# Diagonal blocks for the expert adds: from VectorE to ScalarE

## What was changed

ScalarE builds the diagonal blocks in place of VectorE, at the same places in the list of stages. VectorE built a quarter with one multiply of 512 columns, for all four rows; ScalarE makes one scaled copy of 128 columns for each row that TensorE adds, and leaves out the others. The semaphore is raised once for each quarter, as before. Both rings and the choice of who adds which row are the same.

```diff
+def pe_rows(j, q):
+    return [k for k in range(QUARTER * q, QUARTER * q + QUARTER) if adder(j, k) == "pe"]
...
         @block.scalar
...
+            def make_diag(j, q):
+                t = ITEMS[j][1]
+                m = 4 * j + q
+                act.wait_ge(*amounts_done.after(j))
+                if m >= ND:
+                    act.wait_ge(*added["pe"].after(steps[QUARTER * (m - ND + 1) - 1]))
+                where = spread if t == SAMPLE else ident
+                for k in pe_rows(j, q):
+                    last = act.activation(diag[:, m % ND, k % QUARTER, 0:ROWS[t]], where[:, 0:ROWS[t]], ACT.Copy,
+                                          scale=amount[:, j % 2, k:k + 1])
+                last.then_inc(diag_made.sem, 1)
...
                         act.activation(act_hid[:, (j - 1) % 2, :], hid[:, (j - 1) % 2, :], ACT.Gelu)\
                             .then_inc(gelu_done.sem, 1)
+                    if 0 < j <= ITEM_COUNT and k == 1:
+                        make_diag(j - 1, 0)
+                    elif 0 < j <= ITEM_COUNT and k % QUARTER == 3 and k < TOPK - 1:
+                        make_diag(j - 1, k // QUARTER + 1)
...
         @block.vector
...
-            def make_diag(j, q):
-                if j < 0:
-                    return
-                t = ITEMS[j][1]
-                m = 4 * j + q
-                if m >= ND:
-                    dve.wait_ge(*added["pe"].after(steps[QUARTER * (m - ND + 1) - 1]))
-                full = [P, QUARTER, ROWS[t]]
-                where = spread if t == SAMPLE else ident
-                dve.tensor_tensor(diag[:, m % ND, :, 0:ROWS[t]], where[:, :].unsqueeze(1).to_broadcast(full),
-                                  amount[:, j % 2, QUARTER * q:QUARTER * q + QUARTER].unsqueeze(2).to_broadcast(full),
-                                  ALU.mult).then_inc(diag_made.sem, 1)
...
                         if k == 1:
                             make_amounts(j - 1)
-                            make_diag(j - 1, 0)
-                        elif k % QUARTER == 3 and k < TOPK - 1:
-                            make_diag(j - 1, k // QUARTER + 1)
```

More of the change, by code:

```diff
@@ L675, in encoder @@
         amounts_done = Signal(sem("amounts_done"), range(ITEM_COUNT))
-        diag_made = Signal(sem("diag_made"), [(j, q) for j in range(ITEM_COUNT) for q in range(4)])
+        diag_made = Signal(sem("diag_made"), [(j, q) for j in range(ITEM_COUNT) for q in range(4)
+                                              if pe_rows(j, q)])
         added = {who: Signal(sem(f"added_by_{who}"), [x for x in steps if adder(*x) == who])
```

## What the kernel has to compute

```python
def peer_tokens(xb, w_q, sub_keys, u_tab, v_tab):
    ...
    g = jax.nn.softmax(sc, axis=-1)
    u_sel = jnp.take(u_tab, idx, axis=0)
    hid = jnp.einsum('td,thkd->thk', xb, u_sel).astype(jnp.float32)
    a = (g * jax.nn.gelu(hid, approximate=False)).astype(xb.dtype)
    return jnp.einsum('thk,thkd->td', a, jnp.take(v_tab, idx, axis=0))
```

## Where the time went without the edit

| | before |
|---|---|
| time, median of 3 | 3,679.85 us (3,676.45 to 3,691.97) |
| profiled execution | 3,697.63 us, span 3,695.9 us |
| TensorE / VectorE / ScalarE / GpSimd busy | 2,759.7 / 2,754.7 / 864.4 / 2,285.6 us |
| mean rate from and to HBM | 342 GB/s |
| granted clock of TensorE, mean | 0.854 |
| diagonal builds on VectorE | 256 of 128x512 and 16 of 128x128 |
| row adds on VectorE (line 1255) | 364 of 1,088, the other 724 on TensorE |

### One profiled run, no edit

The page is one execution under the profiler, slowest core; times in us unless marked ns, Lnnn a source line. Parts: engine busy times, 40 slices in busy tenths (PEclk is TensorE's granted clock), DMA queues, the critical chain, the costliest instruction groups (busy, mean ns, idle before and its releaser), DMA issues.

```text
span 3695.9 us, 27603 instructions
## 1 busy us (share of the span) xinstructions
PE 2759.7 (75%) x7340; PEld 1297.5 (35%) x7340; DVE 2754.7 (75%) x6521; ACT 864.4 (23%) x1543; POOL 2285.6 (62%) x2198
## 2 busy tenths in 40 slices
PE   8646768988776777877867789888777776765667
PEld 4423424453422333443522234453432332221212
DVE  0277797688798888678887987877898878877661
ACT  3403212663110013244100142552200102200012
POOL 0055566567566666667766677757766666777761
PEclk9768789988888888988888889979888887877779
DMA  5289998989899999999999999989999999999992
GB/s 198 87 317 341 350 366 336 340 309 342 305 324 353 359 381 404 414 382 354 394 349 356 369 399 381 411 293 337 354 355 353 348 365 364 412 401 374 357 378 94
DMA packets 330258, 1266.54 MB, mean 343 GB/s; under 512 B 38068, under 2 KB 39092, under 8 KB 323448
## 3 DMA queue, kind: packets, MB, share of 16 engines
q0 software_dynamic: 313344, 1140.99, 82.1%
q1 hardware_dynamic: 16760, 123.79, 8.4%
HBM read 1256.96 MB, written 6.82 MB: 342 GB/s over the span
## 4 chain that ended last, share of the span: by engine, by line
DVE 35%; PE 27%; issue 14%; POOL 9%; another core or an unknown queue 6%; DMA 5%; ACT 4%; ACTq 0%; DVEq 0%; SPq 0%; POOLq 0%
DVE urows L1218 12%; PE bank L1470 8%; PE experts L1497 8%; POOL urows L833 4%; POOL vrows L833 4%; PE bank L1480 3%; DMA urows<-in_peer_u,idx 3%; DMA vrows<-in_peer_v,idx 3%; DVE h L1255 2%; PE att_out L1470 2%; DVE work L1114 2%; DVE diag L1244 2%; DVE part L1180 1%; DVE work L1174 1%
## 5 line engine op out<-in xcount | busy, mean ns | idle before, releaser
L1497 PE MATMUL experts<-vrows,diag 128*128 128x512 f32 (+1 forms) x2896 | 1559.1, 690 | 570.1 <-DVE diag L1244 272.7
L833 POOL DMA_INDIRECT urows<-in_peer_u,idx x1024 | 1087.6, 1062 | 695.0 <-issue 257.3
L1218 DVE CUSTOM_DVE_ANT_0 urows<-urows,query 128x1024 f32<-128x1024 f32 x1088 | 1311.2, 1210 | 241.2 <-DMA urows<-in_peer_u,idx 153.1
L833 POOL DMA_INDIRECT vrows<-in_peer_v,idx x1024 | 1067.1, 1042 | 558.2 <-issue 283.2
L1497 PEld LDWEIGHTS experts<-vrows,diag 128*128 128x128 f32 (+1 forms) x2896 | 585.6, 212 | 1405.3 <-issue 1093.7
L1255 DVE SCALAR_TENSOR_TENSOR h<-vrows,amount,h 128x1024 f32<-128x1024 f32 x364 | 466.4, 1281 | 0.0
L1470 PE MATMUL bank<-weights,xT 128*128 128x512 f32 (+1 forms) x944 | 434.7, 614 | 15.1 <-ACT xT L893 12.3
L1470 PEld LDWEIGHTS bank<-weights,xT 128*128 128x128 f32 (+1 forms) x944 | 168.2, 181 | 263.0 <-issue 248.5
L884 ACT ACTIVATE work<-bank 128x256 f32<-128x256 f32 (+2 forms) x74 | 31.1, 421 | 769.1 <-PE bank L1666 257.0
L1244 DVE TENSOR_TENSOR diag<-ident,amount 128x512 f32<-128x512 f32 x256 | 175.7, 686 | 9.3 <-remote 3.9
L1480 PE MATMUL bank<-xT,weights 128*128 128x288 f32 (+2 forms) x640 | 144.2, 385 | 19.8 <-ACT work L884 8.1
(11 more groups left out here) (192 smaller groups left out, 2716.5 us busy)
## 6 DMA issues: line engine op xcount, KB each, us to landing
weights<-in_w_in SPq DMA_DIRECT2D x20, 2048.0 KB
weights<-in_w_out SPq DMA_DIRECT2D x10, 2048.0 KB
weights<-in_w_peer_q SPq DMA_DIRECT2D x10, 2048.0 KB
urows<-in_peer_u,idx POOLq DMA_INDIRECT x1024
vrows<-in_peer_v,idx POOLq DMA_INDIRECT x1024
weights<-in_w_ple_gate SPq DMA_DIRECT2D x8, 2048.0 KB
weights<-in_w_ple SPq DMA_DIRECT2D x4, 1024.0 KB
weights<-in_sub_keysT SPq DMA_DIRECT2D x5, 512.0 KB
```

The lines of the kernel that those rows point to most:

```text
L833: pool.indirect_dma_start(out=rows[:, where, :], out_offset=None, in_=table, in_offset=bass.IndirectOffsetOnAxis(ap=index, axis=0))\
L1218: dve.tensor_tensor_reduce(row, row, query[:, :], 1.0, 0.0, ALU.mult, ALU.add, hid[:, j % 2, k:k + 1]).then_inc(dotted.sem, 1)
L1497: last = pe.matmul(experts[c][0:ROWS[t], :], diag[:, (4 * j + q) % ND, k % QUARTER, 0:ROWS[t]], vrows[:, n % NV, 512 * c:512 * c + 512], s ...
```

## Measured

Run time went up by 0.96%.

| | before | after |
|---|---|---|
| time, median of 11 runs each, side by side | 3,691.97 us (3,668.83 to 3,699.89) | 3,719.88 us (3,707.72 to 3,738.63) |
| ratio of after to before, 95% interval | | 1.0096 (1.0068 to 1.0124) |
| profiled execution | 3,697.63 us, span 3,695.9 us | 3,749.05 us, span 3,747.3 us |
| VectorE / ScalarE busy | 2,754.7 / 864.4 us | 2,604.3 / 1,077.3 us |
| mean rate from and to HBM | 342 GB/s | 337 GB/s |

The kernel became about 1% slower: 0.0096 of 3,692 us is 35 us, and the two medians lie 28 us apart. The profiled execution after is some 29 us above the median of its kernel and above all of its 11 runs, so single sums of its trace are to be read with that in mind.

What follows compares the result with a forecast made beforehand. The prediction took no single engine to bound the expert phase. A gain of 74 us, less 20 for late first blocks and some 10 for DMA-filled stretches, gave about 44 us off 3,680: 3,636 us, range 3,580 to 3,695 us.

Steps and rivals of the forecast that it cites:

- The first block comes about 0.3 us later: 68 x 0.3 = 20 us back.: Expert phase: each of 68 items needs its first block at once after VectorE's amounts; its lateness costs 20 us.
- ScalarE is busy for only a third of the busiest stretches, so it has room.: Expert phase: ScalarE can take the 724 scaled copies, about 267 us at 369 ns each.
- Their share of the chain is 2%, about 74 us: Expert phase: taking 256 large block builds, 175.7 us, and some small ones off VectorE gains about 74 us.
- that a late VectorE had not yet built: Expert adds: TensorE stood idle 272.7 us for diagonal blocks that VectorE had not yet built.
- The other three blocks no longer wait for a late VectorE.: Expert phase: an item's blocks after the first are mostly built ahead on ScalarE; no separate size given.
- The DMA engines as a cap, at 385 GB/s: Gather traffic: DMA engines full near 385 GB/s, so almost no gain in the late stretch; some 10 us taken off.
- The named way to the slower side: ScalarE's blocks stand behind its waits for TensorE, first blocks about 1 us late: about 3,748 us; slower by over 0.5%, 0.14.
- The price of 68 us: Slower side: 68 first blocks each about 1 us late, added to 3,680 for about 3,748 us.

## Review

### Why the prediction was wrong

The kernel became slower by 35 us (ratio 1.0096, 1.0068 to 1.0124; 3,719.88 us, outside the range of 3,580 to 3,695 us) where 44 us less was forecast. The gain that was counted on was hardly there, and the first diagonal block of an item comes late from ScalarE, which is the main cause of the loss. In the traces it was complete on average 0.77 us after the amounts when VectorE built it, and 1.73 us after them when ScalarE did. TensorE had run out of other work when the amounts came in 48 of the 68 items, and its first expert add began 0.59 us later on average (2.68 to 3.27 us); 68 x 0.59 is 40 us. Moving only these first blocks to ScalarE, with three quarters of the blocks still on VectorE, gave a ratio of 1.0103 (1.0063 to 1.0143), the whole loss; moving all others and leaving the first on VectorE gave 1.0028 (0.9997 to 1.0058). With the blocks nearly as late (1.66 us) and TensorE not waiting for them, nothing was lost (0.9949).

- "The first block comes about 0.3 us later: 68 x 0.3 = 20 us back." The direction was right and the size was off by a factor of three: 0.96 us on average, 65 us in sum. The term held only the longer build, and that part is about right (0.67 to 0.86 us from its first instruction to its last, 0.2 us). It put at nothing the time before the first copy, on average 0.76 us more after the amounts than on VectorE, while ScalarE does what stands ahead of the block in its list. This is not spread evenly: in 50 of the 68 items the copy began within 0.25 us of the amounts, in the other 18 it came 0.56 to 7.3 us after them; in one item it worked off a softplus with two table loads of 1.28 us and began the block 3.5 us after the amounts, where VectorE, which makes the amounts itself, was at it 0.2 us after they began. The split of the 0.96 us is read from the traces; no run separates the two parts. The Trainium skill, in "Perfetto Trace Analysis", section "Tensor Engine Instruction (MATMUL, LD_WEIGHTS)", says that ScalarE is a strict FIFO; this trace agrees, with the block of that item begun only behind the softplus, 3.5 us after the amounts.
- "ScalarE is busy for only a third of the busiest stretches, so it has room." True for throughput, and the reason why no wait ahead of the block was counted: with all waits and all copies on ScalarE, but TensorE not waiting for them, the ratio was 0.9949, the same as with no block built by anyone. A busy share says nothing about how soon an engine comes to a piece of work that another one waits for.
- "Their share of the chain is 2%, about 74 us" as gain. This step failed by the most. VectorE's time itself was worth 0.0007, or 2.6 us, within the measurement: 0.9956 with VectorE building blocks that nobody waits for, 0.9949 with nobody building them. What the blocks cost in the kernel before was TensorE's wait for them, 16 us by the first of these two ratios. So some 19 us (10 to 28) were to be had, not 74. The share of a chain counts the time that a group lies on one path, and other waits step in when it goes: here TensorE waited for the amounts and for v rows instead. The 272.7 us that were read as waits for blocks "that a late VectorE had not yet built" support no larger gain: split by what was missing, TensorE stood idle for 252.3 us before its first adds because the amounts were not there, and for 130.5 us in all because a block was not. VectorE was relieved of 150 us of work and the time did not follow.
- "The other three blocks no longer wait for a late VectorE." They did not, mostly: TensorE's idle time for them fell from 93.0 to 52.8 us. But TensorE then waited longer for the amounts (252.3 to 311.0 us), as it also did where it waited for no block at all (301.7 us), so this gain did not reach the time: with only the later blocks on ScalarE it was 1.0028 of before. Part of the longer wait in the kernel after is that the amounts themselves came later in its trace.
- The DMA engines as a cap, at 385 GB/s, for which 10 us were taken off. No run shows the 10 us, and 385 GB/s is not the most that was moved: over slices of a fortieth of the span the kernel before reached 414 GB/s. What limits the kernel with the blocks gone is not settled; in that kernel the late stretch from 3,100 to 3,500 us stood at a DMA share of 0.99 with 388 GB/s, and the stretch from 700 to 1,100 us at 0.90 with 324 GB/s, nearly what they were before.
- The named way to the slower side, ScalarE's order making every first block about 1 us late, is in the main what happened (0.96 us on average). That the mean came so near is partly luck: in 18 items the first copy began up to 7.3 us late and in most at once, and the blocks did not stand behind waits for TensorE's adds. In no item was the first block's slot still in use when the amounts came, and with only the first blocks on ScalarE, where no wait of its copies for TensorE's adds shows, the block was complete as late (1.72 us). The price of 68 us took all of the lateness as lost; 35 us was lost. That in 20 of the 68 items TensorE still had other work when the amounts came is part of the difference; the rest was not followed up.

How the lateness goes on: TensorE gives v buffers back later, and GpSimd waits for them 305.6 us in place of 230.0. That this wait moves with the builder of the first block was seen in both directions (246.4 us with the first blocks on VectorE, 286.6 us with only these on ScalarE). VectorE's wait for u rows, which rises from 153.1 to 199.9 us, is no part of it: it was 190.0 us with no block built by anyone, and 163.8 us with only the first blocks on ScalarE, where the loss is whole. Which wait carries the loss on from GpSimd is not shown.

### What to carry to other kernels

A small piece of work that another engine waits for at once is best left on the engine that makes its input, even if that is among the busiest: moved to an idler engine it pays that engine's place in its list, here 0.76 us on average on top of 0.2 us for the longer build, most of it in the 18 of 68 items where a long piece of other work stood ahead. Before counting on relief, run the kernel with the work taken out altogether: that bound was 19 us here, against the 74 us that the chain's share suggested. If work is to be moved off a busy engine, look first for the parts whose consumer comes later, and expect no more than that bound from them; here the later blocks alone on ScalarE gave no gain (ratio 1.0028, 0.9997 to 1.0058).

### What the runs showed of the hardware

A scaled copy of 128 columns from SBUF to SBUF took 386 ns (median) on ScalarE, and one of 32 columns 307 ns. The Trainium skill, in "ScalarE: Activation LUTs", section "What ACT_TABLE_LOAD costs", gives 186 ns plus 93 ns for a pointer operand plus 0.833 ns for each element, by which an estimate is 386 ns and 306 ns: the trace agrees. The same section of the Trainium skill puts a table switch at 1,283 ns for the load and about 2.66 us with a drain; the load here took 1.28 us too, but the function behind it began 0.01 us after the load's end (1635.52 + 1.28 to 1636.81 us, the Gelu ahead of item 26, shown with the result), and the load of the softplus began 0.02 us after the function ahead of it ended (1637.16 + 0.28 to 1637.46 us). In 265 of the 356 loads of the kernel after, less than 0.1 us lies on either side, so no drain shows there.
